# Expert weight rows dealt to partitions in contiguous runs, with strided gather and transposes

### What is the reference?

```python
def expert_block(xb):
    scores = jax.nn.sigmoid((xb @ router_w).astype(jnp.float32))
    _, sel = lax.top_k(scores + router_b.astype(jnp.float32), TOPK_EXPERTS)      # 4 of 32
    w = jnp.take_along_axis(scores, sel, axis=-1)
    w = w / jnp.sum(w, axis=-1, keepdims=True) * ROUTE_SCALE
    gates = jnp.sum(jax.nn.one_hot(sel, N_EXPERTS, dtype=jnp.float32) * w[..., None], axis=1)
    a, u = jnp.split(jnp.einsum('td,edf->tef', xb, w_gu), 2, axis=-1)            # w_gu (32, 1024, 512)
    h = jax.nn.silu(a) * u * gates[..., None].astype(xb.dtype)
    routed = jnp.einsum('tef,efd->td', h, w_dn)                                  # w_dn (32, 256, 1024)
    ...
```

### Which lines change?

Partition p now holds rows 8p to 8p+7 of an expert's up/gate weights, and rows 2p and 2p+1 of its down weights, where it held rows p, 128+p, 256+p, ... before. In HBM these are one run of 16 KB and one of 8 KB for each partition, against eight runs of 2 KB and two of 4 KB. The contraction order has to match, so the gather takes every eighth column of the bf16 hidden states, and the two transposes every second column of the float32 activations. The `over` path keeps the old layout.

```diff
-        gu_d = w_expert_gu[0].rearrange("e (k p) n -> e p k n", p=P)
-        dn_d = w_expert_dn[0].rearrange("e (f p) n -> e p f n", p=P)
+        gu_d = w_expert_gu[0].rearrange("e (p k) n -> e p k n", p=P)
+        dn_d = w_expert_dn[0].rearrange("e (p f) n -> e p f n", p=P)
+        over_gu_d = w_expert_gu[0].rearrange("e (k p) n -> e p k n", p=P)
+        over_dn_d = w_expert_dn[0].rearrange("e (f p) n -> e p f n", p=P)
...
                 for k in range(KD):
                     for b in range(TB):
                         for n in range(3):
-                            ins = T.matmul(banks(0, 2)[:, k * P:(k + 1) * P], h_terms[b][n][:, k * P:(k + 1) * P],
+                            ins = T.matmul(banks(0, 2)[:, k * P:(k + 1) * P], h_terms[b][n].rearrange("t (p k) -> t k p", k=KD)[:, k, :],
                                            slot_of[q][:, b, :], start=(b == 0 and n == 0), stop=(b == 1 and n == 2))
...
                 for f in range(2):
-                    T.transpose(banks(3)[:, f * P:(f + 1) * P], hid[:, f * P:(f + 1) * P], ident)
+                    T.transpose(banks(3)[:, f * P:(f + 1) * P], hid.rearrange("s (p f) -> s f p", f=2)[:, f, :], ident)
```

More of the change, by code:

```diff
@@ L424, in load @@
                     after_first(sp, o_dn, e, e)
-                    sp.dma_start(wslot(0).rearrange("p (k n) -> p k n", k=KD), gu_d[e]).then_inc(o_w, 16)
-                    sp.dma_start(wslot(1)[:, 0:2 * D].rearrange("p (f n) -> p f n", f=2), dn_d[e]).then_inc(o_w, 16)
+                    sp.dma_start(wslot(0).rearrange("p (k n) -> p k n", k=KD), over_gu_d[e]).then_inc(o_w, 16)
+                    sp.dma_start(wslot(1)[:, 0:2 * D].rearrange("p (f n) -> p f n", f=2), over_dn_d[e]).then_inc(o_w, 16)
                 load(0)
```

### What did one profiled run look like?

The page is one execution under the profiler, slowest core; times in us unless marked ns, Lnnn a source line. Parts: engine busy times, 40 slices in busy tenths (PEclk is TensorE's granted clock), DMA queues, the critical chain, the costliest instruction groups (busy, mean ns, idle before and its releaser), DMA issues.

```text
span 658.8 us, 8766 instructions
## 1 busy us (share of the span) xinstructions
PE 621.1 (94%) x3576; PEld 414.7 (63%) x3591; DVE 282.2 (43%) x572; ACT 150.5 (23%) x271; POOL 25.2 (4%) x34
## 2 busy tenths in 40 slices
PE   1999999999999999999998999999999999999982
PEld 0988888766899898888557644444444444444420
DVE  5205999778898714111146212222222222222226
ACT  0311113733212310110013022222222222222220
POOL 4010000000000000100000000000000000000001
PEclk9999999999999999999999999999999999999996
DMA  9993854240300183690783389999999999995201
GB/s 286 387 382 125 293 193 153 104 151 4 124 1 1 68 300 143 223 359 1 276 302 125 128 309 395 393 379 388 379 372 380 379 381 379 384 381 199 65 0 65
DMA packets 64961, 154.17 MB, mean 234 GB/s; under 512 B 1614, under 2 KB 2756, under 8 KB 64932
## 3 DMA queue, kind: packets, MB, share of 16 engines
q1 hardware_dynamic: 62868, 147.11, 60.9%
q0 software_dynamic: 1488, 4.62, 2.0%
q10 hardware_dynamic: 576, 2.03, 1.1%
HBM read 152.69 MB, written 1.06 MB: 233 GB/s over the span
## 4 chain that ended last, share of the span: by engine, by line
PE 88%; DVE 5%; ACT 2%; DMA 2%; issue 1%; POOL 0%; POOLq 0%; ACTq 0%; DVEq 0%
PE ps L1174 33%; PE ps L1466 17%; PE ps L1497 9%; PE ps L1435 7%; PE ps L1446 6%; PE ps L1182 5%; PE ps L1313 2%; DMA consts<-in_c_f 2%; PE ps L1400 2%; PE ps L1511 1%; PE ps L1483 1%; PE ps L1168 1%; PE ps L1286 1%; ACT pool L582 1%; PE ps L1210 1%
## 5 line engine op out<-in xcount | busy, mean ns | idle before, releaser
L1174 PE MATMUL ps<-hT,ring 128*128 128x256 f32 x864 | 192.0, 380 | 0.3 <-DVEq L906 0.3
L1174 PEld LDWEIGHTS ps<-hT,ring 128*128 128x128 f32 x864 | 163.0, 190 | 23.6 <-issue 2.2
L1466 PE MATMUL ps<-ring,pool 128*64 128x512 f32 x320 | 70.4, 592 | 0.0
L1111 DVE SCALAR_TENSOR_TENSOR pool<-ps,small,pool 128x512 f32<-128x512 f32 x32 | 24.0, 751 | 79.7 <-ACT pool L698 79.7
L1466 PEld LDWEIGHTS ps<-ring,pool 128*64 128x64 f32 x320 | 23.4, 137 | 45.2 <-issue 45.2
L1435 PEld LDWEIGHTS ps<-pool 128*128 128x128 bf16 x768 | 42.9, 98 | 13.2 <-issue 13.2
L854 DVE SCALAR_TENSOR_TENSOR pool<-pool 128x256 f32<-128x256 f32 x120 | 47.8, 479 | 0.3
L1435 PE MATMUL ps<-pool 128*128 128x128 bf16 x768 | 45.6, 219 | 0.9 <-issue 0.9
L1174 PE MATMUL ps<-pool,ring 128*128 128x256 f32 x192 | 45.4, 379 | 0.0
L1466 PE MATMUL ps<-pool 128*64 128x512 f32 x192 | 42.3, 593 | 0.0
L1174 PEld LDWEIGHTS ps<-pool,ring 128*128 128x128 f32 x192 | 36.5, 190 | 5.0
(11 more groups left out here) (244 smaller groups left out, 649.5 us busy)
## 6 DMA issues: line engine op xcount, KB each, us to landing
ring<-in_w_expert_gu SPq DMA_DIRECT2D x20, 2048.0 KB, 12.8
ring<-in_w_in SPq DMA_DIRECT2D x14, 2048.0 KB, 13.1
pool<-in_w_expert_gu SPq DMA_DIRECT2D x12, 2048.0 KB, 10.4
ring<-in_w_expert_dn SPq DMA_DIRECT2D x10, 2048.0 KB, 10.7
pool<-in_w_expert_dn SPq DMA_DIRECT2D x6, 2048.0 KB, 10.8
ring<-in_w_out SPq DMA_DIRECT2D x2, 2048.0 KB, 14.3
ring<-in_w_att_proj SPq DMA_DIRECT2D x1, 2048.0 KB, 7.4
ring<-in_w_conv_proj SPq DMA_DIRECT2D x1, 2048.0 KB, 7.8
```

Source lines behind the costliest of these rows:

```text
L1111: V.scalar_tensor_tensor(yo[:, half * 512:(half + 1) * 512], banks(half), slot_g[:, q_:q_ + 1], yo_terms[0][half], ALU.mult, ALU.subtract) ...
L1174: ins = T.matmul(dst, w[:, k, c0:c0 + m], src[:, k, :], start=(k == 0), stop=(k == nk - 1))
L1466: ins = T.matmul(banks(2)[e * CAP:(e + 1) * CAP, :], xT[:, k, e * CAP:(e + 1) * CAP], w[:, k, :], start=(k == 0), stop=(k == KD - 1))
```

### How long did it take before?

| what | value |
|---|---|
| median of the runs | 660.07 us |
| span of the profiled execution | 658.8 us |
| TensorE matmul busy | 621.1 us, 94% |
| TensorE weight load busy (overlaps matmul) | 414.7 us, 63% |
| VectorE / ScalarE busy | 43% / 23% |
| DMA | 154.17 MB, mean 234 GB/s |
| chain of waits | PE 88%, DVE 5%, ACT 2%, DMA 2% |

### Did it help?

Change in run time: +0.85%.

The time after is 665.69 us (median of 4 runs, 665.55 to 666.43), beside 659.99 us for the kernel before on the same chip. The ratio is 1.0085, 95% interval 1.0071 to 1.0100: the change makes the kernel 5.7 us slower.

What follows compares the result with a forecast made beforehand. The prediction took TensorE to bound the expert loop, counted nothing for the new transfers or the transposes, and added 32 us for the gather's strided loads: 660 + 32 = 692 us, range 659 to 712.

Steps and rivals of the forecast that it cites:

- What bounds the kernel, and the worth of the new transfers: In the expert loop TensorE, busy 19.92 of 20 us, is the bound; longer contiguous HBM reads are worth nothing.
- Where the cost arises: On TensorE, in the weight loads of the gather's bf16 stationary operand, with columns 16 bytes apart in place of 2.
- How long a strided load is: A strided bf16 gather load was expected to cost like the transpose's, 140 in place of 98 ns.
- What the longer load costs: In the gather, 42 ns more on each of 768 weight loads, 32 us.
- The transposes: 32 transposes step by 8 bytes only; even 50 ns each would be 1.6 us, and none of it was counted.
- The rival that nothing would change: The strided gather load fits under the 56 ns of the matmul before it; time stays 660.1 us; within 0.2% 0.38.

### Why the prediction had the direction right and the size wrong

**What bounds the kernel, and the worth of the new transfers: right.** The prediction said that TensorE bounds the expert loop and that longer contiguous reads end no wait. With the layout of the transfers changed alone, the kernel took 660.07 us against 660.15, although the up/gate transfers landed in 11.3 us in place of 12.8.

**Where the cost arises: right.** The prediction put it on the gather's weight loads, whose bf16 columns now lie 16 bytes apart. This is the main cause: with the gather's stride alone, on the old transfers, the kernel took 665.52 us against 660.15, ratio 1.0080 (1.0063 to 1.0097), nearly the whole of the change's 5.7 us.

**How long a strided load is: nearly right, in part by luck.** It was taken as 140 ns in place of 98; the trace after shows 147. The 140 ns were borrowed from the float32 load of a transpose, and no row showed that a strided bf16 load would stop there: the strided float32 load itself went to 208. (The prediction gives 190 ns for the float32 load of a matmul, where its row has 192; nothing hangs on it.) The Trainium skill, SBUF — State Buffer, section "Door 1: The DMA port swizzle", says that reads which each cross into another 16-byte line pay, and that two hits on a line are needed for full bandwidth. The bf16 traces agree in direction: 98 ns at a step of 2 bytes, 114 at 8, 147 at 16. They differ at 8 bytes, where two columns share a line, which is full bandwidth by that rule: the record still grew by 16 ns, though the time did not. In float32 two columns share a line at a step of 8 bytes as well, and the transpose's load went from 140 to 207 ns. In both the measurement decides.

**What the longer load costs: wrong, and this is the step that failed.** The prediction charged the full 42 ns to each of 768 loads, 32 us. Most of that is hidden. Weight loads run beside the matmuls, and the measured spacings of the gather's matmuls are the longer of two limits: what the matmul's moving columns take, 56 ns for 128 of them, and how long a load occupies the load path. Halving the moving columns separated the two: with contiguous loads the matmuls then start every 29 ns (1.57 us for 48, kernel 640.13 us beside 660.42), so the columns had set the 56 ns; with strided ones they start every 62 ns (3.13 us, kernel 666.41 us), as with all columns, so there the load sets the pace. So the stride at least doubled the occupancy of a load, from at most 29 to 62 ns, but 56 ns were being paid for the matmul already, and only the excess shows. In the kernel after, 48 matmuls take 3.17 us in place of 2.85, 6.6 ns more each, 5.1 us over 16 pairs: about a sixth of the 32 us.

The rows before could have warned of it. The contiguous load's record is 98 ns long, while the next load starts 56 ns later: a record is longer than the time for which it keeps others out. A difference between two such records is not a difference in spacing.

**The transposes: left out of the sum.** The prediction counted nothing for them, and named 1.6 us as what 50 ns on each of the 32 would make. Alone they took the kernel to 661.58 us against 660.15, ratio 1.0018 (1.0008 to 1.0027). The record of a load grew by 67 ns, of which 35 ns showed in the spacing: 0.07 us a pair, 1.1 us in all, nearly a fifth of what the change cost.

**The rival that nothing would change** was the nearer guess in size. It named the right condition, a load that fits under the 56 ns of a matmul. A load of stride 16 bytes misses it by 6 to 7 ns, and one of stride 8 bytes meets it: 660.50 us against 660.15, ratio 1.0004 (0.9995 to 1.0014). The condition, put to the load's occupancy rather than its record, would have given a few microseconds. As an estimate from the rows before: four float32 loads with one-column matmuls start 113 ns apart, with records of 192 ns, so a record is 79 ns longer than the spacing. The expected 140 ns less 79 make 61, or 5 ns above the 56: 4 us on 768 loads, 664 us. The difference is no constant (for the strided load 147 ns stand beside 63), so this gives a size and no more. The row with the 192 ns:

```profile
L1483 PEld LDWEIGHTS ps<-consts,pool 128*128 128x128 f32 x64 | 8.4, 192 | 0.0
```

### What carries over to other kernels?

Price a slower weight load by the spacing of matmul starts, as the larger of the matmul's own pace and the load's occupancy, not by the growth of the load's record: here 49 ns more on the record were 6.6 ns more between two matmuls, and with half the moving columns 72 ns more (98 to 170) were 33. Where an engine has no idle time and the transfers run ahead of it, as here, a layout that only made the transfers better brought nothing (660.07 us against 660.15). Ask how much is in hand: with the gather cut to half of its moving columns the old layout's transfers landed after 18.4 us in place of 12.8, so with a still faster TensorE the layout could come to matter, which was not run. A stride on the operands of the bounding engine gained nothing here and could only cost. How much depends on the step: in the bf16 stationary columns of this gather 8 bytes cost nothing measurable and 16 bytes 5.4 us.

### What did the runs show of the hardware?

- A weight load of 128 bf16 columns had a record of 98 ns contiguous, 114 ns at a step of 8 bytes and 147 ns at 16 bytes. It kept the next one out for at most 29 ns contiguous, and for 62 ns at 16 bytes.
- A load of 128 float32 columns for a transpose went from 140 to 207 ns at a step of 8 bytes, and 35 ns of the 67 showed in the spacing of each of the two transposes.
- Runs of 8 and 16 KB in place of 2 and 4 KB cut the packets from 31544 to 6602 in 200 us, and the queue's share of the DMA engines from 102% to 96%, at much the same bandwidth (383 and 373 GB/s), since TensorE paces the loads. With the layout alone it was 379 GB/s at 96%.
- The record of a load is no fixed property of the load: the strided one showed 147 ns beside 128 moving columns and 170 ns beside 64, at the same spacing of 62 to 63 ns. The row with 64:

```profile
L1435 PEld LDWEIGHTS ps<-pool 128*128 128x128 bf16 x768 | 48.3, 170 | 13.2 <-issue 13.2
```
